# A finished slot's bank is copied one multiplication earlier in the first attention, and the output projection starts with its gain row already loaded and two column groups ahead of the halo's norm

## The chip, the cores and the metric

The program runs on all 8 cores of one Trainium2 chip, each working on its own part; no core waits for another inside the program. The metric is the device time of the slowest core, in microseconds (us), lower being better. The engines are called TensorE (PE in the profile; PEld is its weight load), VectorE (DVE), ScalarE (ACT), GpSimd (POOL) and SyncE (SP). In this kernel GpSimd and SyncE mostly issue transfers.

## The reference

One layer of a residual block on x of shape (4, 2048, 2048). Cut to what matters here:

```python
h = rmsnorm(x, g_attn_pre);  proj = h @ w_in          # q, k, v of 8 heads x 128, and latents
# first attention (stick breaking), for s < t:
#   A[t,s] = sigmoid(z_ts) * prod_(s<j<t) (1 - sigmoid(z_tj)),   o_sb = A @ v
# second attention: softmax over a chunk mask, 8 heads, low-rank q / kv:  o_mla
mixed = concat(rmsnorm(o_sb, g_out_sb), rmsnorm(o_mla, g_out_mla))
x = x + rmsnorm(mixed @ w_o, g_attn_post)
h = rmsnorm(x, g_ffn_pre)
u = causal_depthwise_conv(h @ w_up);  y = (gelu(gate) * val) @ w_down
x = x + rmsnorm(y, g_ffn_post)
```

## The kernel before, in words

Each core keeps 1024 rows of one batch element as its own and computes keys and values of the whole sequence. The program has five stages on the time axis: norms and first projections (to about 205 us), the first attention with the projections of the next head woven in (to about 592 us), the second attention (to about 766 us), the output projection with residual and norm (to about 911 us), then the up and the down projection. Every engine runs its own instructions strictly in the order in which they are written; semaphores (`wait_ge`, `then_inc`) tie the engines together, and nothing reorders at run time. A wait therefore holds all that is queued behind it on its engine.

**First attention.** A head has 20 steps; a step t handles two key blocks, c = 0 and c = 1, of two query slots (`pair_of`). The work of a step is spread over later ones: TensorE computes scores z (L861, L864); ScalarE takes EZ = exp(z) (L935) and SP = ln(1 + EZ) (L958); TensorE sums SP along the keys into banks 2 and 3 (`complete`, L874, and `cumulate`, L883); ScalarE takes EC (L951) of them; DVE multiplies Am = EZ x EC (L989); TensorE multiplies Am with v into bank 4 + c (`weigh`, L894). When a slot's last key block is done (`completes`: at the 12th and 16th step of a head for one bank, at the 20th for both), DVE copies the bank to `ob` (L976), after which TensorE may overwrite the bank (`s_oc`), ScalarE squares it (`sqh`, L944), and DVE scales it into `oT_sb` (L981). Between these, TensorE runs projections of the next head (L799, L801, L804) and DVE evacuates them (`finished`; L828, L831, L834).

**Output projection.** Its unit is a block of rows: first a halo of 16 rows (i = 0), then 8 blocks of 128. A block has four column groups n; a group's number is g = 4i + n, and it takes two products, of `oT_sb` and of `oT_ml` with `wo` (`o_half`, L1059), 8 matmuls each, in one of three pairs of banks, so group g waits for the sum of group g - 3. Per group ScalarE scales one product (`scaled`, L1434) and DVE adds the other (`summed`, L1551; for the halo L1539). Per block follow: `y_stat` on ScalarE (L1441 to L1445), `y_norm` on DVE with `gpost_b` (L1557), `residual` (L1563), `x_stat` (L1450 to L1454), `x_norm` with `gffn_b` (L1569). TensorE transposes the result two blocks later (`turn`, L1365), one quarter behind each group. The two gain rows are broadcast to 128 partitions by transfers that SP issues after the barrier ahead of this stage, and one semaphore counts both.

## Time and profile before

| | |
|---|---|
| median of the 2 timed runs | 1890.15 us |
| the two runs | 1740.46 and 2039.85 us |
| the profiled execution, as timed | 1744.12 us |
| its span (core 5, the slowest) | 1743.1 us |
| spans of all cores | 1732.3 to 1743.1 us |
| TensorE busy | 1671.5 us (96%) |
| DVE busy | 1118.0 us (64%) |
| ScalarE busy | 889.1 us (51%) |

The two timed runs lie far apart. The profiled execution stands beside the lower one, and all rows below are from it. Busy shares are averages over stages; a matmul's end is modelled, so that a busy TensorE can still be pipelined more densely.

### The profile page before, as it was taken

The page shows a single profiled execution, that of the slowest core. Times are in us where ns is not written, and L with a number is a line of the kernel's source. Part 1 is how long each engine was busy: PE and PEld are TensorE (multiplying, and loading weights), DVE is VectorE, ACT ScalarE, POOL GpSimd, SP SyncE. Part 2 cuts the span into 40 slices and gives each one's busy share as a digit, 9 for nine tenths or more (in the row PEclk, how much of TensorE's full clock was granted, in tenths as well). Part 3 has the DMA queues.
Part 4 walks back from the last instruction along what each step waited for, and adds up shares of the span by engine and source line. Part 5 has one row for each costly group of instructions (what it writes and reads, how often), then busy time and mean ns, then how long its engine had stood idle before and what let it go on. Part 6 is the DMA issues. An engine that isn't in the chain of part 4 may idle for free.

```text
span 1743.1 us, 39558 instructions; the slowest of 8 cores (1732.3 to 1743.1 us)
## 1 busy us (share of the span) xinstructions
PE 1671.5 (96%) x13706; PEld 1278.2 (73%) x13706; DVE 1118.0 (64%) x1610; ACT 889.1 (51%) x1552; POOL 133.7 (8%) x256
## 2 busy tenths in 40 slices
PE   5899999999999899989999999999999999999997
PEld 2467777777776677754468888888888888888843
DVE  5774244444446777646678878787878787665553
ACT  4542566666678666655665545454545453211121
POOL 0000000000000000000002111111111110000000
PEclk9999999999999999999999999999999999999999
DMA  9733202113002681035447878787877777537588
GB/s 235 221 56 59 33 14 42 26 26 50 14 14 37 90 128 19 9 69 153 146 122 96 87 85 85 86 86 86 86 86 86 86 88 120 92 49 127 86 191 268
DMA packets 52829, 154.11 MB, mean 88 GB/s; under 512 B 5888, under 2 KB 7440, under 8 KB 48528
## 3 DMA queue, kind: packets, MB, share of 16 engines
q0 software_dynamic: 37344, 97.02, 43.2%
q1 hardware_dynamic: 15296, 54.57, 10.2%
q8 instruction: 119, 1.95, 0.5%
q14 instruction: 70, 0.57, 0.1%
HBM read 231.78 MB, written 16.78 MB: 143 GB/s over the span
## 4 chain that ended last, share of the span: by engine, by line
PE 85%; DMA 6%; DVE 4%; issue 3%; ACT 2%; SPq 0%; DVEq 0%; ACTq 0%; POOLq 0%
PE psA L1675 22%; PE psB L1675 9%; PE psA L1993 8%; PE psB L799 6%; PE psB L804 4%; PE psA L1059 4%; PE psB L1993 3%; PE psB L801 3%; DMA xoB<-x1s 2%; PE psB L1059 2%; PE psA L1135 2%; DMA xa<-x_p 2%; PE psB L1171 2%; PE psA L861 2%; PE psB L894 2%
## 5 line engine op out<-in xcount | busy, mean ns | idle before, releaser
L989 DVE TENSOR_TENSOR Am<-EZ,EC 128x520 bf16<-128x520 f32 (+1 forms) x160 | 107.7, 673 | 194.3 <-ACT EC L951 194.2
L1675 PE MATMUL psA<-h2T,wu 128*128 128x260 f16 x1376 | 166.7, 274 | 2.7 <-ACT U3s L1821 2.5
L1675 PE MATMUL psA<-hsum,wsum 128*128 128x260 f16 x1376 | 166.5, 274 | 0.8 <-ACT U2s L1814 0.8
L1675 PEld LDWEIGHTS psA<-h2T,wu 128*128 128x128 f16 x1376 | 133.7, 97 | 21.8 <-issue 3.4
L1675 PEld LDWEIGHTS psA<-hsum,wsum 128*128 128x128 f16 x1376 | 134.2, 98 | 19.4 <-issue 1.1
L1321 POOL DMA_DIRECT2D wu<-wup_p x176 | 93.0, 535 | 633.6 <-PE psA L1675 243.8
L951 ACT ACTIVATE EC<-psA 128x520 f32<-128x520 f32 (+1 forms) x160 | 93.0, 582 | 85.7 <-PE psA L883 84.3
L799 PE MATMUL psB<-xT,wk 128*128 128x512 bf16 x448 | 115.9, 378 | 1.5 <-DVE kT L828 1.5
L1149 ACT ACTIVATE Pm<-psA 128x520 bf16<-128x520 f32 (+1 forms) x160 | 89.1, 558 | 51.7 <-PE psA L1136 33.3
L935 ACT ACTIVATE EZ<-psA 128x520 f32<-128x520 f32 (+1 forms) x160 | 93.2, 582 | 40.9 <-PE psA L864 20.1
L804 PE MATMUL psB<-wv,xT 128*128 128x256 bf16 x768 | 99.4, 272 | 0.0
L958 ACT ACTIVATE SP<-EZ 128x520 bf16<-128x520 f32 (+1 forms) x160 | 97.4, 609 | 0.2
L1824 ACT ACTIVATE cv<-psA 128x520 f32<-128x520 f32 x43 | 26.0, 605 | 132.3 <-PE psA L1675 132.3
L1868 DVE SCALAR_TENSOR_TENSOR Yg<-cg,gp_s,A0g 128x1032 f32<-128x1032 f32 x44 | 56.9, 1294 | 41.4 <-ACT A0g L1803 41.4
L1675 PE MATMUL psB<-hsum,wsum 128*128 128x260 f16 x688 | 83.3, 274 | 0.0
L1675 PE MATMUL psA<-hsum,wu 128*128 128x260 f16 x688 | 83.3, 274 | 0.0
L1675 PE MATMUL psB<-h2T,wsum 128*128 128x260 f16 x688 | 83.3, 274 | 0.0
L1803 ACT ACTIVATE A0g<-cg,gp_s 128x1040 f32<-128x1040 f32 x43 | 54.0, 1257 | 56.0 <-DVE cg L1860 56.0
L804 PEld LDWEIGHTS psB<-wv,xT 128*128 128x128 bf16 x768 | 73.0, 98 | 8.4
L1135 PE MATMUL psA<-qn,kn 128*128 128x260 bf16 (+1 forms) x320 | 75.9, 263 | 0.1
L1136 PE MATMUL psA<-qr,krT 128*128 128x260 bf16 (+1 forms) x320 | 76.0, 262 | 0.0
L1675 PEld LDWEIGHTS psB<-h2T,wsum 128*128 128x128 f16 x688 | 67.1, 98 | 9.1
(339 smaller groups left out, 3576.6 us busy)
## 6 DMA issues: line engine op xcount, KB each, us to landing
wu<-wup_p POOLq DMA_DIRECT2D x176, 256.0 KB, 7.7
xa<-x_p SPq DMA_DIRECT2D x32, 512.0 KB, 9.6
wo<-w_o POOLq DMA_DIRECT2D x4, 2048.0 KB, 18.5
xr<-x_own SPq DMA_DIRECT2D x8, 1024.0 KB, 8.6
x1s<-yv SPq DMA_DIRECT2D x8, 1024.0 KB, 5.9
wd_last<-wdn_last POOLq DMA_DIRECT2D x4, 1408.0 KB, 19.8
out<-y SPq DMA_DIRECT2D x14, 384.0 KB, 8.6
wd_c<-wdn_quarters POOLq DMA_DIRECT2D x3, 1408.0 KB, 12.5
```

What stands on the lines that cost most here:

```text
L799: r = mm(PS(b, 0, 512), wk[:, i, :], xT[:, i, n * 512:(n + 1) * 512], start=(i == 0), stop=(i == 15))
L804: r = mm(PS(b, 256 * (i // 16), 256 * (i // 16) + 256), xT[:, k, t * 128:(t + 1) * 128], wv[:, k, :], start=(k == 0), stop=(k == 15))
L935: act.activation(EZ[t % 4][:, :, lo:CH], psA[:, 0:2, lo:CH], AF.Exp).then_inc(s_ez, 1)
L951: act.activation(EC[:, :, lo:CH], psA[:, 2:4, lo:CH], AF.Exp).then_inc(s_ec, 1)
L958: act.activation(SPt[t % 3][:, :, lo:CH], EZ[t % 4][:, :, lo:CH], AF.Ln, bias=1.0).then_inc(s_spl, 1)
L989: dve.tensor_tensor(Am[i % 2][:, :, lo:CH], EZ[i % 4][:, :, lo:CH], EC[:, :, lo:CH], ALU.mult).then_inc(s_am, 1)
L1059: r = mm(PS(b, 0, 512), o_lhs(g, f, ORDER[i]), wo[:, 8 * g + f, n * 512:(n + 1) * 512], start=(f == 0), stop=(f == 7))
L1135: mm(PS(b, lo, CH), kn[i][:, kb * 128:(kb + 1) * 128], qn[i][:, s, lo:CH], start=True, stop=False)
L1149: act.activation(Pm[t % 3][:, :, lo:CH], psA[:, b:b + 2, lo:CH], AF.Exp, scale=SC_ML).then_inc(s_p, 1)
L1321: pool.dma_start(out=wu[ct % 2][j][:], in_=src).then_inc(s_wu[ct % 2][j % 2], 16)
L1675: r = mm(PS(b + s, 0, CH), weights[:, k, :], moving[:, k, s, 0:CH], start=(start and k == 0), stop=(k == 7), skip_group_check=True)
L1993: return mm(PS(b + tbl // 2, 256 * (tbl % 2), 256 * (tbl % 2) + 256), stationary[:, k, 128 * tbl:128 * tbl + 128], moving[:, k, :], start= ...
```

## The change

In the first attention DVE's copy of a finished bank moves from the start of step e + 4 into step e + 3, in front of that step's multiplication Am. Scaling into `oT_sb` stays in step e + 4.

For the projection, `gpost_b` gets its place and its load during the second attention: SP waits until the first attention's tiles are free, then issues it, and it counts on the semaphore of the mask load. After the barrier SP loads the halo's rows first, then `gffn_b`. GpSimd's first four weight loads wait until `gffn_b` has landed. For the first full block, ScalarE scales groups 0 and 1 before the halo's statistic, and DVE sums them before the halo's norm; group 2's sum follows the halo's residual and group 3's its x norm. The halo's norm waits for `gpost_b` alone, its x norm for `gffn_b`. From the third block (i = 2) on the order is as before.

```diff
@@ -673,6 +673,8 @@
     qr.append(AR.alloc("qr1", [128, 4, CHP], BF16))
     om = [AR.alloc(f"om{i}", [128, CH], F32) for i in range(2)]
     sqm = AR.alloc("sqm", [128, 4, CH], BF16)
+    gpost_b = AR.alloc("gpost_b", [128, D], F32)
+    s_gb2 = sem("ffn_row_loaded")
 
     chain_a = [(3, kb) for kb in range(15, -1, -1)] + [(0, kb) for kb in range(3, -1, -1)]
     chain_b = [(2, kb) for kb in range(11, -1, -1)] + [(1, kb) for kb in range(7, -1, -1)]
@@ -733,7 +735,7 @@
         return place
 
     place = unit_sched()
-    s_mml, s_wo = sem("mml_loaded"), sem("wo_loaded")
+    s_mml, s_wo = sem("mml_or_post_row_loaded"), sem("wo_loaded")
     s_wm = [sem(f"wm_loaded{i}") for i in range(2)]
     s_wuv, s_wuv1 = sem("wuv_or_wdp6_loaded"), sem("wuv1_or_wdp7_loaded")
     s_pj, s_pje = sem("proj_matmul"), sem("proj_evac")
@@ -965,21 +967,20 @@
 
         for t in range(NT + 4):
             e = t - 4
-            if e >= 0:
-                for c in completes(e):
-                    s = pair_of(e)[c][0]
-                    h = e // 20
-                    dve.wait_ge(s_f, e + 1)
-                    if ends[e][c] > 0:
-                        dve.wait_ge(s_oq[c], ends[e][c])
-                        dve.wait_ge(s_oe[c], ends[e][c])
-                    dve.tensor_copy(ob[:, c, :], PS(4 + c, 0, CH)).then_inc(s_oc[c], 1)
             finished(2 * t)
             if e >= 0:
                 for c in completes(e):
                     dve.wait_ge(s_oc[c], ends[e + 1][c])
                     dve.tensor_scalar(oT_sb[:, e // 20, pair_of(e)[c][0], :], ob[:, c, :], gp[:, GOSB + e // 20:GOSB + e // 20 + 1], None,
                                       ALU.mult).then_inc(s_oe[c], 1)
+            o = t - 3
+            if 0 <= o < NT:
+                for c in completes(o):
+                    dve.wait_ge(s_f, o + 1)
+                    if ends[o][c] > 0:
+                        dve.wait_ge(s_oq[c], ends[o][c])
+                        dve.wait_ge(s_oe[c], ends[o][c])
+                    dve.tensor_copy(ob[:, c, :], PS(4 + c, 0, CH)).then_inc(s_oc[c], 1)
             i = t - 2
             if 0 <= i < NT:
                 dve.wait_ge(s_ec, i + 1)
@@ -1276,6 +1277,17 @@
         dve.tensor_tensor(ssq[:, 1, 0:8], PSV(7, [[2, 8]]), ssq[:, 1, 0:8], ALU.add)
         dve.tensor_tensor(ssq[:, 1, 8:9], PS(7, 16, 17), ssq[:, 1, 8:9], ALU.add).then_inc(s_mue, 1)
 
+    def c_sp_rows():
+        sp.wait_ge(s_am, NT)
+        sp.wait_ge(s_spl, NT)
+        sp.wait_ge(s_c, NT)
+        sp.wait_ge(s_f, NT)
+        for c in range(2):
+            sp.wait_ge(s_oe[c], 16)
+            sp.wait_ge(s_oq[c], 16)
+        sp.dma_start(out=gpost_b[:], in_=bass.AP(grow, 0, [[0, 128], [1, D]])).then_inc(s_mml, 16)
+
+    c_sp_rows()
     c_pool()
     b_pe()
     c_pe()
@@ -1294,13 +1306,11 @@
 
     wu = [[AR.alloc(f"wu0_{j}", [128, 8, 128], F16) for j in range(4)]]
     h2T = AR.alloc("h2T", [128, 2, 16, 2, CH], F16)
-    gpost_b = AR.alloc("gpost_b", [128, D], F32)
     gffn_b = AR.alloc("gffn_b", [128, D], F32)
     xr = [AR.alloc(f"xr{i}", [128, D], F32) for i in range(2)]
     xnb = [AR.alloc(f"xnb{i}", [128, D], BF16) for i in range(2)]
     yv = [AR.alloc(f"yv{i}", [128, D], F32) for i in range(2)]
     tp = [AR.alloc(f"tp{i}", [128, 512], F32) for i in range(2)]
-    s_gb2 = sem("norm_rows_loaded")
     s_xr = [sem(f"xr_loaded{i}") for i in range(2)]
     s_x1 = [sem(f"x1_stored{i}") for i in range(2)]
     s_wu = [[sem(f"wu_front_loaded{i}"), sem(f"wu_back_loaded{i}")] for i in range(2)]
@@ -1321,9 +1331,6 @@
         pool.dma_start(out=wu[ct % 2][j][:], in_=src).then_inc(s_wu[ct % 2][j % 2], 16)
 
     def d_sp():
-        sp.dma_start(out=gpost_b[:], in_=bass.AP(grow, 0, [[0, 128], [1, D]])).then_inc(s_gb2, 16)
-        sp.dma_start(out=gffn_b[:], in_=bass.AP(grow, D, [[0, 128], [1, D]])).then_inc(s_gb2, 16)
-
         def load_x(i):
             tb = ORDER[i]
             src = x_halo.ap() if tb == 8 else x_own.ap()[tb * 128:(tb + 1) * 128, :]
@@ -1332,6 +1339,7 @@
             sp.dma_start(out=xr[i % 2][0:rows(i), :], in_=src).then_inc(s_xr[i % 2], 16)
 
         load_x(0)
+        sp.dma_start(out=gffn_b[:], in_=bass.AP(grow, D, [[0, 128], [1, D]])).then_inc(s_gb2, 16)
         for i in range(9):
             if i + 1 < 9:
                 load_x(i + 1)
@@ -1492,7 +1500,13 @@
                 act.activation(dst, src, AF.Copy).then_inc(s_h2A, 1)
 
         scaled_halo()
-        for i in range(1, 9):
+        scaled(1, 0)
+        scaled(1, 1)
+        y_stat(0)
+        scaled(1, 2)
+        x_stat(0)
+        scaled(1, 3)
+        for i in range(2, 9):
             y_stat(i - 1)
             scaled(i, 0)
             if i >= 2:
@@ -1589,26 +1603,26 @@
             dve.wait_ge(s_ox1, 10)
             dve.scalar_tensor_tensor(xnb[0][:, c], yv[0][:, c], rsA[:, 49:50], gffn_b[:, c], ALU.mult, ALU.mult).then_inc(s_xn, 1)
 
-        for i in range(9):
-            if i == 1:
-                dve.wait_ge(s_gb2, 32)
-            if i >= 1:
-                y_norm(i - 1)
-            if i == 0:
-                summed_halo()
-            elif i < 9:
-                summed(i, 0)
-            if i >= 1:
-                residual(i - 1)
-            if 1 <= i < 9:
-                summed(i, 1)
+        summed_halo()
+        summed(1, 0)
+        summed(1, 1)
+        dve.wait_ge(s_mml, 32)
+        y_norm(0)
+        residual(0)
+        summed(1, 2)
+        dve.wait_ge(s_gb2, 16)
+        x_norm(0)
+        summed(1, 3)
+        for i in range(2, 9):
+            y_norm(i - 1)
+            summed(i, 0)
+            residual(i - 1)
+            summed(i, 1)
             if i == 3:
                 halo_masked()
-            if i >= 1:
-                x_norm(i - 1)
-            if 1 <= i < 9:
-                summed(i, 2)
-                summed(i, 3)
+            x_norm(i - 1)
+            summed(i, 2)
+            summed(i, 3)
         dve.wait_ge(s_om2, 36)
         h_sum(0, 0)
         h_sum(2, 0)
@@ -1725,6 +1739,7 @@
             dve.wait_ge(s_hs, hsum_no(1, s))
             dve.tensor_tensor(out, hq(1, 0)[:, :, s, :], hsum[:, 1, :, s, :], ALU.subtract).then_inc(s_hs, 1)
 
+    pool.wait_ge(s_gb2, 16)
     for j in range(4):
         pool_load_wu(0, j)
     d_sp()
@@ -2356,7 +2371,7 @@
                 yh = y_unit(tb, h)
                 dve.tensor_tensor(yh, yh, gfp_b[:, 768 * h:768 * h + 768], ALU.mult).then_inc(s_yg, 1)
 
-        dve.wait_ge(s_gb2, 48)
+        dve.wait_ge(s_gb2, 32)
         dve.wait_ge(s_fq, fq_no("c12", 2))
         for tb in range(4):
             gain(tb)
```

In the rows of order below, a row is one instruction (or several alike, xN) with its line, its operation, the tile it writes and those it reads. DVE in the first attention, around the 16th step of the first head, before:

```order
L989 TENSOR_TENSOR Am_48_1900<-EZ_45_1897,EC_1898 128x520
L989 TENSOR_TENSOR Am_47_1899<-EZ_39_1891,EC_1898 128x520
L834 CAST vv_35_1887<-psB 128x512
L976 COPY ob_1901<-psB 128x260
L981 TENSOR_SCALAR oT_sb_1889<-ob_1901,gp_s 128x260
L989 TENSOR_TENSOR Am_48_1900<-EZ_40_1892,EC_1898 128x520
```

The same place in the changed kernel:

```order
L990 TENSOR_TENSOR Am_48_1900<-EZ_45_1897,EC_1898 128x520
L983 COPY ob_1901<-psB 128x260
L990 TENSOR_TENSOR Am_47_1899<-EZ_39_1891,EC_1898 128x520
L836 CAST vv_35_1887<-psB 128x512
L974 TENSOR_SCALAR oT_sb_1889<-ob_1901,gp_s 128x260
L990 TENSOR_TENSOR Am_48_1900<-EZ_40_1892,EC_1898 128x520
```

The copy of the bank moved ahead of one multiplication and one evacuation; the scaling stayed.

DVE at the start of the output projection, from the halo's sums on, with what each row waits for, before:

```order
L1539 SCALAR_TENSOR_TENSOR yv0_89_13394<-psA,rso,tp0_91_13396 16x512 [waits o_sb_scaled] x3
L1557 SCALAR_TENSOR_TENSOR yv0_89_13394<-yv0_89_13394,rsA,gpost_b_83_13388 16x2048 [waits norm_rows_loaded,y_rsqrt]
L1551 SCALAR_TENSOR_TENSOR yv1_90_13395<-psA,rso,tp0_91_13396 128x512 [waits o_sb_scaled]
L1563 TENSOR_TENSOR yv0_89_13394<-yv0_89_13394,xr0_85_13390 16x2048 [waits y_normed,xr_loaded0]
L1551 SCALAR_TENSOR_TENSOR yv1_90_13395<-psB,rso,tp1_92_13397 128x512 [waits o_sb_scaled]
L1569 SCALAR_TENSOR_TENSOR xnb0_87_13392<-yv0_89_13394,rsA,gffn_b_84_13389 16x2048 [waits x1_rsqrt,x1_ready]
L1551 SCALAR_TENSOR_TENSOR yv1_90_13395<-psA,rso,tp0_91_13396 128x512 [waits o_sb_scaled]
L1551 SCALAR_TENSOR_TENSOR yv1_90_13395<-psA,rso,tp1_92_13397 128x512 [waits o_sb_scaled]
```

The same place in the changed kernel:

```order
L1553 SCALAR_TENSOR_TENSOR yv0_89_13403<-psA,rso,tp0_91_13405 16x512 [waits o_sb_scaled] x3
L1565 SCALAR_TENSOR_TENSOR yv1_90_13404<-psA,rso,tp0_91_13405 128x512 [waits o_sb_scaled]
L1565 SCALAR_TENSOR_TENSOR yv1_90_13404<-psB,rso,tp1_92_13406 128x512 [waits o_sb_scaled]
L1571 SCALAR_TENSOR_TENSOR yv0_89_13403<-yv0_89_13403,rsA,gpost_b_78_1930 16x2048 [waits mml_or_post_row_loaded,y_rsqrt]
L1577 TENSOR_TENSOR yv0_89_13403<-yv0_89_13403,xr0_85_13399 16x2048 [waits y_normed,xr_loaded0]
L1565 SCALAR_TENSOR_TENSOR yv1_90_13404<-psA,rso,tp0_91_13405 128x512 [waits o_sb_scaled]
L1583 SCALAR_TENSOR_TENSOR xnb0_87_13401<-yv0_89_13403,rsA,gffn_b_84_13398 16x2048 [waits ffn_row_loaded,x1_rsqrt,x1_ready]
L1565 SCALAR_TENSOR_TENSOR yv1_90_13404<-psA,rso,tp1_92_13406 128x512 [waits o_sb_scaled]
```

Two sums stand ahead of the halo's norm instead of behind it, and the residual now follows the norm directly.

SP's issues from the mask load on, before:

```order
L776 DMA mskm_1907<-mml 128x1320 [waits proj_matmul]
L1324 DMA gpost_b_13388<-grow 128x2048 [waits phase_barrier]
L1325 DMA gffn_b_13389<-grow 128x2048
L1332 DMA xr_85_13390<-x_halo 16x2048
L1332 DMA xr_86_13391<-x_own 128x2048
```

The same in the changed kernel:

```order
L778 DMA mskm_1907<-mml 128x1320 [waits proj_matmul]
L1288 DMA gpost_b_1930<-grow 128x2048 [waits weights,softplus,cum_matmul,av_matmul,osb_scaled0,osb_squared0,osb_scaled1,osb_squared1]
L1339 DMA xr_85_13399<-x_halo 16x2048 [waits phase_barrier]
L1342 DMA gffn_b_13398<-grow 128x2048
L1339 DMA xr_86_13400<-x_own 128x2048
```

The load of the first gain row moved ahead of the barrier, and the second gain row behind the halo's rows.

## Rows read from the trace of the kernel before

**Rows 1.** All cores: span and mean granted TensorE clock.

```profile
core 5: 1743.1 us, clock 0.994
...
core 7: 1732.3 us, clock 0.996
```

**Rows 2.** What TensorE waited for, whole span: us, times, longest.

```profile
PE psA L1059 <- DVE yv L1551: 7.7, 1, 7.7
...
PE psB L894 <- DVE ob L976: 7.1, 9, 0.9
...
PE psB L1365 <- DVE xnb L1590: 1.1, 1, 1.1
```

**Rows 3.** Timeline, first attention, 16th step: start, us, engine, instruction, [idle before <- releaser].

```profile
232.76 0.39 PE L894 MATMUL psB<-Am,vv 128*128 128x260 bf16 x2
...
233.85 0.70 DVE L989 TENSOR_TENSOR Am<-EZ,EC 128x520 bf16<-128x520 f32 x1 [1.83 <-ACT EC L951]
...
234.56 0.60 ACT L935 ACTIVATE EZ<-psA 128x520 f32<-128x520 f32 x1 [0.35 <-DVE Am L989]
235.07 0.42 DVE L976 COPY ob<-psB 128x260 f32<-128x260 f32 x1
235.58 0.42 ACT L944 ACTIVATE sqh<-ob 128x260 bf16<-128x260 f32 x1 [0.42 <-DVE ob L976]
...
235.63 0.33 PE L894 MATMUL psB<-Am,vv 128*128 128x130 bf16 x2 [0.89 <-DVE ob L976]
...
235.91 0.59 ACT L951 ACTIVATE EC<-psA 128x520 f32<-128x520 f32 x1
...
236.66 0.70 DVE L989 TENSOR_TENSOR Am<-EZ,EC 128x520 bf16<-128x520 f32 x1 [0.72 <-ACT EC L951]
```

**Rows 4.** Timeline of the same head's 20th step.

```profile
242.70 0.38 PE L894 MATMUL psB<-Am,vv 128*128 128x260 bf16 x2
...
243.57 0.43 DVE L989 TENSOR_TENSOR Am<-EZ,EC 128x260 bf16<-128x260 f32 x1 [0.88 <-ACT EC L951]
```

**Rows 5.** Timelines at the projection's start: core 5's DVE, ScalarE, TensorE; core 7's DVE.

```profile
772.95 3.08 DVE L1539 SCALAR_TENSOR_TENSOR yv<-psA,rso,tp 16x512 f32<-16x512 f32 x4 [2.71 <-ACT tp L1427]
784.18 2.34 DVE L1557 SCALAR_TENSOR_TENSOR yv<-yv,rsA,gpost_b 16x2048 f32<-16x2048 f32 x1 [8.15 <-DMA gffn_b<-grow]
...
787.22 2.27 DVE L1563 TENSOR_TENSOR yv<-yv,xr 16x2048 f32<-16x2048 f32 x1
...
792.44 2.34 DVE L1569 SCALAR_TENSOR_TENSOR xnb<-yv,rsA,gffn_b 16x2048 bf16<-16x2048 f32 x1 [2.29 <-ACT rsA L1454]
...
798.99 2.35 DVE L1557 SCALAR_TENSOR_TENSOR yv<-yv,rsA,gpost_b 128x2048 f32<-128x2048 f32 x1 [2.88 <-ACT rsA L1445]
...
776.12 1.91 ACT L1441 ACTIVATE xnb<-yv 16x2048 bf16<-16x2048 f32 x1 [1.15 <-DVE yv L1539]
...
778.84 0.69 ACT L1434 ACTIVATE tp<-psA,rso 128x512 f32<-128x512 f32 x1
...
789.58 1.91 ACT L1450 ACTIVATE xnb<-yv 16x2048 bf16<-16x2048 f32 x1 [9.48 <-DVE yv L1563]
...
777.90 1.89 PE L1059 MATMUL psA<-wo,oT_ml 128*128 128x512 bf16 x8
787.45 3.57 PE L1059 MATMUL psA<-wo,oT_sb 128*128 128x512 bf16 x8 [7.66 <-DVE yv L1551]
...
796.97 0.25 PE L1365 MATMUL psB<-cbf_s,xnb 16*128 16x16 bf16 x4
...
777.81 2.34 DVE L1557 SCALAR_TENSOR_TENSOR yv<-yv,rsA,gpost_b 16x2048 f32<-16x2048 f32 x1 [5.21 <-DMA gffn_b<-grow]
```

**Rows 6.** Transfers of 740 to 900 us: size, median us from issue to landing.

```profile
gffn_b<-grow SPq DMA_DIRECT2D x1, 1024.0 KB, 13.3
```

**Rows 7.** Two stretches of core 5; the last three numbers: granted clock, DMA share, GB/s.

```profile
787.40:793.20 5.80, 5.75 (x15) 2.08 (x16) 3.51 (x3) 3.13 (x5) 0.00 (x0) 0.55 1.00 224
...
926.70:929.00 2.30, 2.28 (x21) 2.03 (x22) 1.76 (x3) 0.01 (x1) 0.00 (x0) 1.00 1.10 182
```

## The prediction, made before the changed kernel was run

> **What bounds the kernel now.** I looked at the cores first [rows 1]: core 5 is the slowest, the page is its page, and its span of 1743.1 us stands against 1744.12 us for that execution as timed, so about 1 us lies outside the span. Of the two timed runs one agrees with that within 0.3% (1740.46 us) and the other took 2039.85 us; their median, 1890.15 us, describes neither. I work against 1744.12 us, and expect a repeated measurement to fall between a result worked from it and one worked from 1740.46 us. TensorE is busy for 96% of the span, so I read next what TensorE waits for [rows 2]. Two of its waits are touched by the change: 7.7 us once, in front of the output projection's groups, for the DVE line that sums them (L1551), and 7.1 us in nine waits of up to 0.9 us in the first attention, for the DVE copy that empties a finished slot's bank (L976). Outside them nothing that the change touches holds TensorE. So no gain can come from less work, only from these 14.8 us and the slower clock that follows the long wait.
>
> **First attention, the copy one multiplication earlier.** Each head completes slots at its 12th, 16th and 20th step, in all 24 places with 32 copies. Only at the 16th step does TensorE stand, and in the last head, whose work between the products differs, briefly at the 12th too. The timeline of one such place [rows 3] reads: the last product of the slot starts at 232.76 and ends at 233.15; DVE is idle until the multiplication Am at 233.85; then come an evacuation of vv and only at 235.07 the copy, 0.42 long; ScalarE waits for it with the square (0.42 idle), and TensorE with the next product, 0.89 idle, until 235.63. In the new order the copy stands in front of Am. It can start about 0.1 after the product, at 233.25, and ends at 233.67, inside DVE's 1.83 us of idleness: the move costs nothing there. If the wait for EC were shorter than now by over 0.2 us, the copy would push Am instead.
>
> What does TensorE get of the 0.89? It cannot simply run on. The scores of the next step need EZ (ends 235.16), and the next product but one needs the following Am (236.66), which follows EC (235.91), which on ScalarE follows the square. With the copy early, ScalarE goes from EZ to the square at 235.1 and to EC at about 235.45, so EC, Am and the product behind it come 0.4 to 0.5 us earlier, not 0.89. TensorE's own work between the two products (four short scores, four long projections, four short sums, about 1.7 us) would let it arrive earlier than that, so ScalarE's chain is the one that is late next. I take 0.5 us at each of the six full places, 0.45 at the seventh and about 0.5 together at the two small waits of the last head: 4.0 us. The bounds are 7.1 us (all of [rows 2], if the chain has slack I don't see) and 0 (if ScalarE gives none of it back).
>
> At the 20th step two copies (0.76 us) go in front of Am. There the product ends at 243.08 and Am starts at 243.57 [rows 4], so the copies end near 243.95 and Am is about 0.4 us late. Queued behind Am is TensorE's next product, but that one needs the two copies as well, and before they ended at about 244.7; now Am ends at 244.4. I cost it at nothing; if it counted, it would be 8 places by 0.4, 3.2 us of loss. At the 12th step the rows read as at the 16th without the wait: nothing either way. The end of the stage has the last copies in front of a last value evacuation, worth a few tenths in either direction; I leave it at 0.
>
> **The gain row's load.** SP's wait before the new load of gpost_b has nothing behind it on SP until the projection, since mskm is already issued there. The load of 1 MB falls into the second attention, where TensorE waits for no transfer. The Pool queue's four weight loads now wait for gffn_b; they are read only after the projection, over 100 us later. Both cost nothing.
>
> **Start of the projection.** In the profile [rows 5] the sums of the 16 halo rows end at 776.03. ScalarE takes the statistic (776.12, done before 778.84), then DVE stands 8.15 us for gffn_b and begins the norm of the halo at 784.18: its wait names both gain rows, though it reads only gpost_b. Behind this norm on DVE is the sum of the first column group, between the norm and the residual, which TensorE needs for its fourth group; hence TensorE's 7.66 us. The new order removes the wait for gffn_b and puts two sums ahead of the norm. Walking the new order with the same durations: ScalarE first scales two groups, 0.6 each (0.69 less the overlap), 776.12 to 777.3; statistic to norm 2.86 (as 789.58 to 792.44), so the norm at 780.2; 2.34 for it, about 0.2 for the residual that now directly depends on it, 2.27 for the residual: 785.0; statistic, x norm at 787.9; it ends at 790.3; last sum of the block 0.73: 791.0; next statistic, 2.9: the second block's norm at 793.9. Before it was at 798.99. This chain is **5.1 us** earlier. The new load order puts the halo's rows in front of gffn_b, and even if gffn_b takes its old 13.3 us [rows 6] from 771.2, it is there at 784.5, before 787.9.
>
> TensorE itself: its fourth and fifth groups run at once behind 777.90 and end at 786.7, with no wait for sums (777.6 and 778.3 are early enough). Then comes the transpose of the halo, which needs the x norm's end at 790.3: a **new wait of 3.6 us** where the transpose before stood at 796.97 with 2.2 us to spare. Groups go on at about 790.6 against 797.2, 6.6 us earlier.
>
> So TensorE gains 6.6 and the chain 5.1. Which counts? From block to block both go at nearly the same pace, and at the end of the stage TensorE waits 1.1 us for the last x norm [rows 2]: the chain closes the stage. I take 5.1 us. From there the work is dense on TensorE and DVE and should only move. On the other cores the same holds with other sizes: core 7 waited only 5.21 us for gffn_b [rows 5], so it gains about 2.9 us less, but its span was 10.8 us below core 5's [rows 1], and core 5 stays the one that counts.
>
> **Sum.** 4.0 + 5.1 = 9.1 us. From 1744.12 that is 1735.0; from 1740.46 it is 1731.4. I forecast 1734 us.
>
> **Rivals.** (a) The clock falls in the new wait. After the 7.66 us wait the granted clock was 0.55 for 5.8 us, while at 926.7, right behind a wait of 2.5 us, it was 1.00 [rows 7]; the new wait of 3.6 us lies between these. At the lower level TensorE did the 16 products from 787.45 in about 5.8 us instead of 3.5, so it would lose some 2.3 us: 6.6 becomes 4.3, less than the chain's 5.1. The gain is then 8.3 us, 1736 us. The Trainium skill (TensorE: Matmul & The Clock Gate, Part 1: The HAM clock gate) says that the clock is set by how busy TensorE has lately been, that idleness brings it to half, and that the same kernel can meet it differently from run to run. By that rule this rival is to be expected on some cores; the trace agrees as to the long wait.
>
> (b) The first attention returns nothing: EC's chain through ScalarE is already the pace. For it: ScalarE's idle time at these places is only 0.42 us, half of TensorE's. Against it: ScalarE's idle time is itself caused by the copy. Gain 5.1: 1739 us (1735 from the lower run).
>
> (c) Everything counts: 7.1 in the first attention and TensorE's 6.6 in the projection, if the chain's steps overlap better than I walked them. Gain 13.7: 1730 us, 1727 from the lower run. Against it stands the 1.1 us wait at the end.
>
> (d) Slower. DVE waits in order: if the slot's last product ends late, the copy holds Am, and with it ScalarE's next EC and TensorE's product. All copies on the path cost 8 x (0.42 + 0.42 + 0.76) = 12.8 us, which less 5.1 makes 7.7 us slower, 1752 us. It begins to decide where the product ends less than 0.42 us ahead of EC's end. In [rows 3] it is 0.70 ahead of Am, so it fails at two of three places, and at the third [rows 4] the delay is covered. The order shown for both kernels says that the moves are real, so I give nothing to a change that doesn't happen.
>
> **Chances.** Forecast (gain 7.5 to 11) 0.52; (a) 0.12; (b) 0.17; (c) 0.10; (d) 0.04; other 0.05. The range of 8 in 10 reaches from (c) at the lower run, 1727, to a gain of only 3 us, 1741. A measurement of this kernel can tell about 2% (35 us) from no change, and none of the cases reaches that; what is left for either side is a mistake in how runs compare.
>
> **What would show it.** In the changed profile: the nine waits L894 for ob gone, with the square's idle time; at the 20th step Am some 0.4 us later after the product; DVE's 8.15 us wait for gffn_b gone; TensorE waiting once for 3 to 4 us in front of the first transpose rather than 7.7 in front of a group; the second block's norm some 17.8 us after the halo sums end, where it was 23.0; the last wait for xnb longer than 1.1 us, near 2.5. If that last wait is gone or the first transpose is not waited for, my chain is wrong. If the first attention's stage shrinks by under 1 us, (b) holds.

## The result

| | before | changed |
|---|---|---|
| median of the timed runs | 1743.99 us (8 runs) | 1735.19 us (9 runs) |
| their range, outliers left out | 1740.46 to 1744.73 us | 1732.52 to 1738.84 us |
| ratio, outliers left out | | 0.9952, 95% interval 0.9941 to 0.9963 |
| span of the profiled execution's slowest core | 1743.1 us (core 5) | 1734.4 us (core 3) |

The change makes the kernel 8.8 us faster, 6.5 to 10.3 by the interval of the ratio; the forecast was 1734 us with 1727 to 1741. A run far above the others of its kernel, as the 2039.85 us of before, is left out of the ratios, of the ranges and, further down, of the medians.

The slowest core is another one now, core 3, so I compare stages by marks that every core has. The view of one line gives the first and the last start of its instructions. Three marks are enough: the first EZ of the first attention, the first sum of the halo, and the first half of the last x norm, the place where the projection closes. On core 5 of the kernel before:

```profile
L935 ACT ACTIVATE EZ<-psA x160: 377/605/610, 185.2 to 583.1; 128x520 f32<-128x520 f32 x144, 128x260 f32<-128x260 f32 x16
...
L1539 DVE SCALAR_TENSOR_TENSOR yv<-psA,rso,tp x4: 737/743/755, 773.0 to 775.3; 16x512 f32<-16x512 f32 x4
...
L1590 DVE SCALAR_TENSOR_TENSOR xnb<-yv,rsA,gffn_b x2: 1280/1282/1285, 909.6 to 910.8; 128x1024 bf16<-128x1024 f32 x2
```

and on core 3 of the changed kernel:

```profile
L937 ACT ACTIVATE EZ<-psA x160: 378/603/605, 184.4 to 578.0; 128x520 f32<-128x520 f32 x144, 128x260 f32<-128x260 f32 x16
...
L1553 DVE SCALAR_TENSOR_TENSOR yv<-psA,rso,tp x4: 739/743/755, 767.0 to 769.3; 16x512 f32<-16x512 f32 x4
...
L1604 DVE SCALAR_TENSOR_TENSOR xnb<-yv,rsA,gffn_b x2: 1279/1282/1285, 899.8 to 901.0; 128x1024 bf16<-128x1024 f32 x2
```

From the first EZ to the halo's sum: 773.0 - 185.2 = 587.8 us before, 767.0 - 184.4 = 582.6 after, **5.2 us** less. From there to the last x norm: 136.6 before, 132.8 after, **3.8 us** less on this core. In front of the first mark core 3 is 0.8 us earlier, behind the last one 1.1 us longer (834.6 against 833.5), and 0.8 + 5.2 + 3.8 - 1.1 is the 8.7 us between the spans. The attention's piece varies by 0.5 us among the cores of before (587.4 to 587.9) and by 0.3 among those of the changed kernel. The start in front of it lies anywhere from 182 to 187 us in both. The last piece varies from 829 to 835 us in both: on the cores above 831, either the granted clock fell behind a TensorE wait of 2.1 to 2.5 us at 916 to 927 us, or TensorE waited a further 1.3 to 2.3 us between 1668 and 1679 us, or both; on the other cores neither happened. Nothing of the change stands there. The projection's piece was 133.3 to 136.8 us on the cores before (median 136.4) and is 131.4 to 131.7 on seven of them now, 132.8 on core 3.

TensorE's waits in the changed kernel, as [rows 2] had them (us, times, longest):

```profile
PE psB L1373 <- DVE xnb L1583: 3.6, 1, 3.6
PE psB L896 <- DVE Am L990: 3.4, 8, 0.7
...
PE psA L863 <- ACT EZ L937: 1.6, 6, 0.3
...
PE psB L1373 <- DVE xnb L1604: 1.1, 1, 1.1
```

The nine waits for the copy are gone, and so is the 7.7 us wait. In their place stand waits for Am (1.8 us in 6 before), six waits for EZ that were not there, and one of 3.6 us for the halo's x norm. The last wait, 1.1 us for the last x norm, is what it was.

The 16th step of the first head, the counterpart of [rows 3]:

```profile
232.03 0.39 PE L896 MATMUL psB<-Am,vv 128*128 128x260 bf16 x2
...
232.52 0.43 DVE L983 COPY ob<-psB 128x260 f32<-128x260 f32 x1 [1.23 <-PE psB L896]
...
233.11 0.70 DVE L990 TENSOR_TENSOR Am<-EZ,EC 128x520 bf16<-128x520 f32 x1 [0.17 <-ACT EC L953]
...
233.82 0.60 ACT L937 ACTIVATE EZ<-psA 128x520 f32<-128x520 f32 x1 [0.36 <-DVE Am L990]
234.06 0.33 PE L896 MATMUL psB<-Am,vv 128*128 128x130 bf16 x2
234.32 0.41 ACT L946 ACTIVATE sqh<-ob 128x260 bf16<-128x260 f32 x1
...
234.67 0.22 PE L863 MATMUL psA<-qT,kT 128*128 128x130 bf16 x1 [0.27 <-ACT EZ L937]
```

The copy fits into DVE's idle time with 0.17 us to spare before Am. TensorE's product no longer waits, but 0.6 us later its next scores wait 0.27 us for EZ: of the 0.89 us, some 0.6 come through. At the 20th step the copies do push Am:

```profile
241.43 0.38 PE L896 MATMUL psB<-Am,vv 128*128 128x260 bf16 x2
...
242.06 0.77 DVE L983 COPY ob<-psB 128x260 f32<-128x260 f32 x2 [0.64 <-PE psB L896]
...
242.74 0.42 DVE L990 TENSOR_TENSOR Am<-EZ,EC 128x260 bf16<-128x260 f32 x1
```

Am starts 1.31 us behind the product, where it was 0.87 before [rows 4].

The projection's start, DVE and then TensorE, the counterpart of [rows 5]:

```profile
766.98 3.08 DVE L1553 SCALAR_TENSOR_TENSOR yv<-psA,rso,tp 16x512 f32<-16x512 f32 x4 [2.71 <-ACT tp L1435]
...
774.07 2.34 DVE L1571 SCALAR_TENSOR_TENSOR yv<-yv,rsA,gpost_b 16x2048 f32<-16x2048 f32 x1 [1.72 <-ACT rsA L1453]
...
781.81 2.34 DVE L1583 SCALAR_TENSOR_TENSOR xnb<-yv,rsA,gffn_b 16x2048 bf16<-16x2048 f32 x1 [2.28 <-ACT rsA L1462]
...
787.69 2.35 DVE L1571 SCALAR_TENSOR_TENSOR yv<-yv,rsA,gpost_b 128x2048 f32<-128x2048 f32 x1 [2.88 <-ACT rsA L1453]
...
784.29 0.25 PE L1373 MATMUL psB<-cbf_s,xnb 16*128 16x16 bf16 x4 [3.57 <-DVE xnb L1583]
784.48 3.59 PE L1060 MATMUL psA<-wo,oT_sb 128*128 128x512 bf16 x8
787.86 3.12 PE L1060 MATMUL psA<-wo,oT_ml 128*128 128x512 bf16 x8
```

The last two rows are the group behind the new wait. Its 16 products take from 784.48 to 790.92, 6.4 us, where the same number took 3.5 us just before the wait. The granted clock says why (core 3; the last three numbers are clock, DMA share, GB/s):

```profile
784.20:786.00 1.80, 1.71 (x8) 0.77 (x9) 0.61 (x1) 1.09 (x1) 0.00 (x0) 0.50 0.22 91
786.00:788.00 2.00, 2.00 (x6) 0.74 (x5) 0.31 (x1) 1.82 (x5) 0.00 (x0) 0.50 0.00 0
```

Behind the 3.57 us wait TensorE was granted the lower of its two levels, 1.2 GHz, for 6.8 us on this core, from just before the wait ended. On the other seven it came back sooner: on core 0 the group takes 784.88 to 790.13, 5.3 us.

### The profile page after: what moved, and what is told of

It reads as the page before. It is cut to its first block, busy times and chain, and to the rows that moved or that the text cites. A ratio compares the mean times of both kernels' runs of the same rounds, so it can differ in the third digit from the quotient of the medians.

```text
span 1734.4 us, 39568 instructions; the slowest of 8 cores (1724.5 to 1734.4 us)
## 1 busy us (share of the span) xinstructions
PE 1671.4 (96%) x13706; PEld 1278.6 (74%) x13706; DVE 1118.8 (65%) x1610; ACT 885.4 (51%) x1552; POOL 133.6 (8%) x256
## 4 chain that ended last, share of the span: by engine, by line
PE 84%; DMA 6%; DVE 4%; ACT 2%; issue 2%; SPq 0%; DVEq 0%; ACTq 0%; POOLq 0%
PE psA L1689 22%; PE psB L1689 9%; PE psA L2008 8%; PE psB L801 6%; PE psB L806 5%; PE psA L1060 4%; PE psB L803 3%; PE psB L2008 3%; DMA xoB<-x1s 2%; PE psB L1060 2%; PE psA L1136 2%; PE psA L863 2%; DMA xa<-x_p 2%; PE psB L1172 2%; PE psA L407 2%
## 5 line engine op out<-in xcount | busy, mean ns | idle before, releaser
L937 ACT ACTIVATE EZ<-psA 128x520 f32<-128x520 f32 (+1 forms) x160 | 93.0, 581 | 41.3 <-PE psA L866 20.9
L1689 PEld LDWEIGHTS psA<-hsum,wu 128*128 128x128 f16 x688 | 67.2, 98 | 9.3
```

The lines of the kernel that those rows point to most:

```text
L937: act.activation(EZ[t % 4][:, :, lo:CH], psA[:, 0:2, lo:CH], AF.Exp).then_inc(s_ez, 1)
L1689: r = mm(PS(b + s, 0, CH), weights[:, k, :], moving[:, k, s, 0:CH], start=(start and k == 0), stop=(k == 7), skip_group_check=True)
```

## The experiments

A and P are of the profiled execution, medians over its 8 cores: A is from the first EZ to the first halo sum, P from there to the last x norm. The time is the median of the timed runs. The ratio is that of the times to runs of the kernel before on the same chip; these had a median of 1745.21 us beside a1 to a4, 1743.79 beside b1 to b4 and 1743.34 beside c1 to c3, so times of different groups are better compared by their ratios.

| kernel | A, us | P, us | time, us | ratio (95%) |
|---|---|---|---|---|
| before | 587.6 | 136.4 | 1743.99 | 1 |
| changed | 582.5 | 131.6 | 1735.19 | 0.9952 (0.9941 to 0.9963) |
| a1 copy alone | 582.4 | 135.4 | 1739.74 | 0.9956 (0.9923 to 0.9990) |
| a2 copy at the 16th step alone | 582.8 | 135.4 | 1740.91 | 0.9968 (0.9928 to 1.0007) |
| a3 changed, copy behind Am | 584.4 | 131.6 | 1738.30 | 0.9965 (0.9917 to 1.0012) |
| a4 changed, square behind EC | 581.3 | 131.7 | 1735.00 | 0.9931 (0.9900 to 0.9962) |
| b1 new loads alone | 587.8 | 130.9 | 1738.70 | 0.9974 (0.9964 to 0.9985) |
| b2 new order of groups alone | 588.3 | 136.2 | 1743.72 | 0.9989 (0.9965 to 1.0013) |
| b3 changed, transpose later | 582.5 | 130.8 | 1733.28 | 0.9937 (0.9920 to 0.9955) |
| b4 changed, wait filled | 582.4 | 130.8 | 1732.55 | 0.9934 (0.9913 to 0.9956) |
| c1 copy and loads | 582.5 | 130.8 | 1733.05 | 0.9941 (0.9927 to 0.9956) |
| c2 copy, loads, square behind EC | 581.3 | 130.8 | 1732.41 | 0.9939 (0.9926 to 0.9952) |
| c3 changed, weight loads not held | 582.4 | 131.6 | 1732.06 and 1732.64 | none from two runs |

The times of one kernel spread by up to 6 us from run to run, with an outlier now and then (1761.01 us in a3), so differences of one or two microseconds are read from A and P. A repeats within a few tenths on most cores, but some cores stand 1 to 2 us above the rest: two in b1, four in b2, three in a4 and one in c2. P is less even wherever the clock falls, as shown below.

**a1, the early copy alone** (before, with the copy block moved):

```diff
-                for c in completes(e):          # at the start of step t, e = t - 4
-                    ...
-                    dve.tensor_copy(ob[:, c, :], PS(4 + c, 0, CH)).then_inc(s_oc[c], 1)
             ...
+            o = t - 3                           # in front of Am of step t
+            if 0 <= o < NT:
+                for c in completes(o):
+                    ...
+                    dve.tensor_copy(ob[:, c, :], PS(4 + c, 0, CH)).then_inc(s_oc[c], 1)
```

> The kernel before with the early copy alone; loads and projection as before. Measured from the first EZ of a core to its first halo sum, the kernel before takes 587.6 us and the changed one 582.5. If the two halves of the change are independent, this kernel takes 582.5 us there, the projection (first halo sum to last x norm) stays at 136.4 us, and the time falls by 5.1 us, to 0.997 of before. If part of what the early copy gives is taken back when the gain rows are waited for (rival), the time falls by less, about 3 us.

A fell by 5.2 us, as in the changed kernel (5.1): the two halves of the change are independent. P stayed about where it was (132.7 to 137.6 us here, 133.3 to 136.8 before), since the wait for both gain rows is still there.

**a2, only the 16th step's copy early:**

```diff
-                for c in completes(e):
+                for c in completes(e):
+                    if e % 20 == 15:
+                        continue                # copied in front of Am, as in a1
```

> The kernel before with the copy moved at the 16th step of each head alone; at the 12th and 20th it stays where it was. My theory (only the 16th step is waited for): about 4.2 of the 5.1 us, since the short wait at the last head's 12th step and the end of the stage keep their price. Rival (the copies at the 12th and 20th steps give something too, by freeing ScalarE's squares): under 3.5 us. Rival in the other sense (the 20th step's copies push Am by 0.4 us, a loss): more than 5.1 us.

A fell by 4.8 of the 5.2 us. So the eight 16th steps carry the gain, 0.6 us each, and the 12th and 20th steps with the end of the stage give 0.3 to 0.4 us, neither a loss. The ratio alone couldn't have told.

**a3, the copy directly behind Am:**

```diff
-            (copy of step t - 3)
             ...
                 dve.tensor_tensor(Am[i % 2][:, :, lo:CH], ...).then_inc(s_am, 1)
+            (copy of step t - 3)
```

> The changed kernel with the copy directly behind Am instead of in front of it, still ahead of the evacuation. By the row, Am ends about 0.1 us before the copy could start, so the bank is free some 0.4 us later than with the copy in front, yet before EZ ends. My theory (ScalarE is late next, TensorE's wait does not count in full): the first attention's stage grows by under 0.1 us a place, under 1 us in all. Rival (TensorE's waits count in full): 0.3 us at 9 places, 2.5 to 3 us more.

A grew by 1.9 us: both theories missed. TensorE's waits (core 7 of this kernel) show two costs where I had thought of one:

```profile
PE psB L896 <- DVE ob L990: 2.9, 8, 0.7
PE psA L863 <- DVE vv L836: 2.2, 6, 0.4
```

The product waits for the copy again, about 0.3 us in the full heads. And the copy now stands in front of the evacuation of vv, which ends the next head's projections: the next scores wait for that evacuation, 0.37 us where they waited 0.27 us for EZ. Comparing every EZ of the two kernels, the stage falls back by 0.24 us at the start of each of five heads, 1.2 of the 1.9 us; the rest comes in the last two. It isn't enough to free the bank early; what the copy is put in front of has a reader of its own.

**a4, the square behind EC and SP on ScalarE:**

```diff
             act.activation(EZ[t % 4]...)
-            (square of a slot completed in step t - 4)
             ...
                 act.activation(SPt[t % 3]..., AF.Ln, bias=1.0).then_inc(s_spl, 1)
+            (square of a slot completed in step t - 4)
```

> The changed kernel with ScalarE's square of a finished slot behind EC and SP of its step instead of in front of EC. My theory says that at the 16th step EC follows the square, and Am and TensorE's product follow EC: without the square in front EC comes 0.3 to 0.4 us earlier, so the stage shrinks by up to 8 x 0.35 = 2.8 us. Rival (TensorE's own work is next, some 0.1 us behind the chain): under 1 us. Slower if the square behind SP delays the next EZ: up to 8 x 0.8 us.

A fell by 1.2 us, between the two (581.2 to 581.4 on five cores; 582.1 to 583.3 on the other three, which I leave open). Step by step over all EZ of core 0, the starts of the second to the sixth head come 0.1 us or less earlier each, 0.3 in all; the starts of the last two heads 0.3 each. At most of the full heads, then, the chain of square, EC and Am was not what held TensorE: its scores waited for EZ, and EZ for Am (0.27 and 0.36 us in the rows of the 16th step above). Why the last two heads differ, and where the rest of the 1.2 us lies, I did not trace.

**b1, the new loads alone** (ScalarE and DVE in the order of before; the two waits split as in the change):

```diff
-        scaled(1, 0); scaled(1, 1); y_stat(0); scaled(1, 2); x_stat(0); scaled(1, 3)
-        for i in range(2, 9):
+        for i in range(1, 9):
             y_stat(i - 1)
```

> The kernel before with the new loads alone: the first gain row during the second attention, the halo's rows ahead of the second gain row, the Pool loads behind it; copy and order of groups as before. The halo's norm then starts as soon as its statistic is there, 5 to 7 us after the first halo sum instead of 8 to 12. TensorE's fourth group waits for the first column sum behind the norm: about 2.2 us in place of 7.7. The first transpose is then waited for little. My theory (the wait for the gain row was the larger part): projection of 131 to 133 us from first halo sum to last x norm, before 136.4. Rival (the reordering brings it): above 135 us.

P is 130.8 or 130.9 us on every core, 5.5 less than before and 0.7 less than in the changed kernel. TensorE stands 2.39 us for the first column's sum, then on core 1 twice 0.4 us:

```profile
781.58 1.89 PE L1061 MATMUL psA<-wo,oT_sb 128*128 128x512 bf16 x8 [2.39 <-DVE yv L1560]
...
789.05 0.24 PE L1374 MATMUL psB<-cbf_s,xnb 16*128 16x16 bf16 x4 [0.41 <-DVE xnb L1578]
789.71 1.89 PE L1061 MATMUL psA<-wo,oT_sb 128*128 128x512 bf16 x8 [0.42 <-DVE yv L1560]
```

On core 1 its 8 products take 1.89 us behind all three: the clock stays at its higher level. On cores 0 and 2 it did not. The stretch behind the 2.39 us wait, on core 0 and on core 1:

```profile
781.00:784.30 3.30, 3.28 (x8) 1.19 (x9) 2.72 (x2) 1.14 (x1) 0.00 (x0) 0.50 1.08 177
781.60:785.00 3.40, 3.40 (x16) 1.53 (x17) 2.68 (x2) 1.29 (x1) 0.00 (x0) 1.00 1.02 127
```

P is the same on both. b1 changes several things at once: the place and time of the first row's load, the wait split in two, the halo's rows ahead of the second row, the held weight loads. Which of them P needs was not tested one by one. In the trace of before (core 5) SP issued the load of gpost_b at 770.39, and sizes and times to landing were:

```profile
gpost_b<-grow SPq DMA_DIRECT2D x1, 1024.0 KB, 6.7
...
xr<-x_halo SPq DMA_DIRECT2D x1, 128.0 KB, 13.5
```

So gpost_b was there at 777.1, before the statistic (778.8): the norm stood for gffn_b, by the shared wait, and not for the row that it reads. Splitting the wait and loading the halo's rows first, with gpost_b loaded where it was, is an untested rival to the early load.

**b2, the new order of groups alone** (loads as before, one wait for both rows ahead of the halo's norm):

> The kernel before with the new order of ScalarE and DVE alone, the loads as before. The halo's norm still waits for both rows, about 11 us after the first halo sum on most cores; then x norm 10 us later. TensorE does two more groups ahead and waits about 7 us in front of the first transpose, followed by the lower clock. My theory: within 1.5 us of before in the projection (135 to 137 us from first halo sum to last x norm, 136.4 before). Rival (the two early groups count in full): 132 to 133 us.

P 136.2 us, nothing gained. It lies between 132.5 and 138.3 us on the cores, 133.3 and 136.8 before. On core 0 TensorE ran its two further groups and then stood 8.63 us in front of the first transpose. The early groups only move TensorE's wait from one instruction to another, as long as the chain of norms starts late.

**b3, the halo's first transpose one group later**, and **b4, the wait filled with matmuls:**

```diff
                 o_half(1, i, n).then_inc(s_om2, 1)
+                if i == 2 and n < 2:            # b3
+                    if n == 1:
+                        turn(0, [0, 1])
+                elif i >= 2:
-                if i >= 2:
                     turn(i - 2, [n])
```

```diff
                 o_half(1, i, n).then_inc(s_om2, 1)
+                if i == 2 and n == 0:           # b4: 16 x 512 columns, results used nowhere
+                    for _ in range(2):
+                        for f in range(8):
+                            mm(PS(6, 0, 512), o_lhs(1, f, ORDER[1]), wo[:, 8 + f, 0:512], ...)
                 if i >= 2:
                     turn(i - 2, [n])
```

> The changed kernel with TensorE's transpose of the halo's first quarter behind the block's second group instead of its first, so that TensorE works through the 3.57 us in which it waited for the halo's x norm. If TensorE is what closes the projection: the wait (3.6) and the slow clock behind it (2.7 to 2.9) go, until DVE's chain of norms is met; TensorE stood 3.4 us behind the second block's norm against 1.9 in the kernel before, with some 2 us of room more, so 2.5 to 3.5 us shorter than the changed kernel's 131.6. If DVE's chain closes it, as I predicted: no change, 131.6 us, and the wait moves to later transposes.

> The changed kernel with 16 additional matmuls of 512 columns in front of the first transpose, into the bank that this transpose then overwrites; their result is used nowhere. They take 3.46 us, about what TensorE waits there. If the lower clock comes from the wait, the granted clock stays at 1.00 and the next 16 products take 3.5 us instead of 6.4. TensorE closes the projection: up to 2.9 us shorter than the changed kernel (128.7 instead of 131.6). DVE's chain closes it: unchanged at 131.6, with the last wait for xnb grown from 1.1 to near 4 us.

Both end at 130.8 us on every core (b4: 130.9 on one), the same floor as b1. b4 changes nothing for DVE's chain, and its TensorE starts the next group no earlier than in the changed kernel; it only keeps the clock (core 0 of b4, timeline and granted clock):

```profile
781.54 3.62 PE L1364 MATMUL psB<-wo,oT_ml 128*128 128x512 bf16 x16
785.27 0.24 PE L1377 MATMUL psB<-cbf_s,xnb 16*128 16x16 bf16 x4
785.44 1.90 PE L1060 MATMUL psA<-wo,oT_sb 128*128 128x512 bf16 x8
```

```profile
784.30:787.70 3.40, 3.28 (x19) 1.45 (x18) 1.49 (x2) 1.82 (x2) 0.00 (x0) 1.00 0.41 172
```

That is worth 0.8 us in P on most cores, and 2 us on a core like core 3. Its last wait for the x norm grew from 1.1 to 1.9 us: now DVE's chain closes the projection, and any further time saved on TensorE is waited away. b3 took the first wait away and met the chain two groups later: 2.07 us for a column's sum. The floor is the chain of statistic, norm, residual, statistic and norm from the halo to the last block.

**The clock, core by core.** The runs with the same waits settle what the clock costs even without b4. "Fell" means that the granted clock went to 0.50 at the wait in question.

| TensorE's wait | kernels | cores whose clock fell | P on these, us | P on the others, us |
|---|---|---|---|---|
| 3.57 us | changed, a3, a4, c3 | 28 of 32 | 131.4 to 132.9 | 130.7 to 130.8 |
| 2.39 us | b1, c1, c2 | 8 of 24 | 130.8 to 130.9 | 130.8 to 130.9 |
| 2.07 us | b3 | 6 of 8 | 130.7 to 130.8 | 130.8 |
| none, filled | b4 | 0 of 8 | | 130.7 to 130.9 |

Of the 28 cores, 19 ran at the lower level for 3.4 us, and their P is 131.4 to 131.7; nine ran so for 6.8 us, and theirs is 132.5 to 132.9. One of the four whose clock stayed up is core 0 of a3, behind its 3.57 us wait:

```profile
788.80:792.40 3.60, 3.60 (x20) 1.50 (x17) 0.72 (x2) 2.93 (x5) 0.00 (x0) 1.00 0.00 0
```

There the changed order of groups reaches the floor too. So the early groups in themselves neither gain nor lose against b1's order; but with them a fall of the clock behind the 3.57 us wait lengthens the stage. Behind the shorter waits of b1, c1, c2 and b3 it does not: TensorE still has time to spare there.

**c1, copy and loads without the new order,** and **c2, with the square moved as well:**

> The early copy and the new loads, with the order of ScalarE and DVE in the projection as in the kernel before (no column groups ahead). From the runs so far: 582.5 us from first EZ to first halo sum and 130.9 us in the projection, 0.7 less than the changed kernel, since TensorE waits 2.4 us instead of 3.57 and its clock stays up. If the two early groups are needed after all: above 131.6 us.

> The same with the square behind EC and SP. From the runs so far: 581.2 us from first EZ to first halo sum, 130.9 us in the projection, so about 2 us less than the changed kernel: 0.994 of the kernel before, or slightly under.

c1 does what b1 said: it is simpler than the changed kernel and no slower, 0.7 us better in P; the intervals of the ratios (0.9941 and 0.9952) overlap. The reason that I had given, that its clock stays up, was wrong: it fell on five of its eight cores, and P is the same there. c2 adds the 1.2 us in A; its time, 1732.41 us with all five runs between 1732.17 and 1732.78, is the lowest median, its ratio not to be told from c1's.

**c3, the weight loads not held back** (the Pool queue's wait for `gffn_b` taken out; nothing depends on it):

> The changed kernel without the Pool queue's wait for gffn_b: its four weight loads start together with gffn_b. My prediction says that gffn_b may take its old 13.3 us without being late for the halo's x norm, so nothing changes: 131.6 us in the projection. Rival (the loads share the transfer engines and the halo's rows or gffn_b come late): the halo's residual or x norm waits for a transfer, and the projection takes 132.5 us or more.

P is 131.6 us. gffn_b landed 9.0 us after its issue instead of 6.8 (core 3 of both; 10.7 on core 2), at 775.2 on core 2, still ahead of its reader at 781.55. Two runs are too few for a ratio; by the stage the hold is worth nothing here.

## Why the prediction was right, and where it was wrong

**First attention, 4.0 us predicted, 5.2 measured.** The mechanism was right: the 16th step's waits vanish, and TensorE gets back only part of the 0.89 us. The size per place was too small, because I had named the wrong successor. By the EZ rows (core 5 before, core 3 now) the six full places gave 0.54 to 0.59 each, 3.5 in all where I had 3.0; the seventh 0.8 for 0.45; the last head 0.9 for 0.5. I let EC, behind the square, decide; in the full heads it is EZ that is late next (0.27 us at each of six heads), held by Am, and a4 shows the square worth 0.1 or less at five of them. In the last head, from the last EZ to the halo's sum, 0.8 us were gained, of which a2's copy gives 0.5.

**The 20th step: right.** Am comes 0.44 us later behind its product, 0.4 predicted, and a1 is no slower than a2 (A 582.4 and 582.8): no one waits for it. **12th step: right** in that nothing is lost.

**The loads: right** in costing nothing, as c3 shows for the hold of the Pool queue.

**The chain at the projection's start: right.** From the first halo sum, predicted and measured: the halo's norm 7.2 and 7.09 us; its x norm 14.9 and 14.83; the second block's norm 20.9 and 20.71; TensorE's new wait 3.6 and 3.57. The residual that now follows its norm directly cost 0.17 us of idleness.

**"The chain closes the stage, 5.1 us": this step failed.** I took the last wait of 1.1 us as proof that DVE's chain closes the projection, and forecast that it would grow to about 2.5. It stayed at 1.06. In that place ScalarE has the evacuations of TensorE's transposes and a copy of its first up products in front of the last statistic, so the wait also lasts when TensorE is the late one; it is tied to TensorE's own arrival. The trace of before (core 5) showed it already:

```profile
904.67 1.10 ACT L1492 ACTIVATE h2T<-psB 128x512 f16<-128x512 bf16 x2 [2.22 <-PE psB L1365]
905.67 0.60 ACT L1512 ACTIVATE cg<-psA 128x520 f32<-128x520 f32 x1
...
906.15 1.06 ACT L1472 ACTIVATE xnb<-yv 128x1024 bf16<-128x1024 f32 x1
```

ScalarE waited 2.22 us for TensorE's transposes and went from there to the statistic without a pause. In b4 (core 0) the second half of the same statistic waits for DVE instead:

```profile
896.68 1.06 ACT L1488 ACTIVATE xnb<-yv 128x1024 bf16<-128x1024 f32 x1 [0.71 <-DVE yv L1602]
```

The clock then decided. **Rival (a) took place**: the group behind the new wait took 5.3 us on core 0 and 6.4 on core 3; the same group takes 3.6 on core 0 of a3, where the clock stayed up. Of TensorE's 6.6 us lead that leaves 3.8 on core 3, where P fell by 3.8 against core 5 of before, and 4.9 on core 0, where it is 5.2 below its own value before. Where nothing lowers the clock (b4, and four of the 32 cores with the same wait) P is 130.8: without the slow stretch the chain does close the stage. My reading of [rows 7], that the clock holds behind a wait of 2.5 us, was one case: core 0 of the same execution had a wait of 2.51 us in the same place and the clock at 0.50 from 926.9 on. The Trainium skill (TensorE: Matmul & The Clock Gate, Part 1: The HAM clock gate), cited for this rival, says that idleness brings the clock to half and that the same kernel can meet it differently from run to run; the traces agree, core by core: behind the same 3.57 us wait the slow stretch covered 7 or 8 products on seven cores of the changed kernel and 14 on core 3, and there was none on four cores of a3 and a4.

The term of 5.1 us was nearly met nonetheless on the median core (136.4 to 131.6, 4.8 us), partly since the chain's floor lies lower than I walked it: 130.8 where my sum from core 5 gives 131.5. **Sum:** 9.1 predicted, 8.8 measured, of an attention term 1.2 too small and a projection term 1.3 too large on the core that sets the end. That the total agreed this well is luck in good part: the two errors cancelled. By its time the changed kernel lies between the forecast, 1734 us, and rival (a)'s 1736.

**The core that counts: wrong.** I argued that core 5 stays the slowest. It was core 3, with 132.8 us in P and a late end (834.6 us), and in other runs of the changed kernel it was others. In the kernel before, too, core 5 was the slowest in only 3 of the 51 runs that are kept beside the experiments and counted in their ratios: one execution does not tell which core is the slow one.

Not foreseen at all: that the early column groups are useless once the norms start early. They let TensorE run ahead into one long wait of 3.57 us, behind which the clock fell on 28 of 32 cores and the stage grew; b1 and c1 end at the floor on all cores without them.

## What to carry to other kernels

When a wait is removed, ask what the freed engine reads next and give it only the time until that; here 0.6 of 0.89 us. Work brought forward for a waiting engine does not shorten the chain behind it: it joins short waits into one long one, and here that one mostly cost clock as well, while the new loads and waits alone brought all of the projection's gain. Before a load is moved, look whether it was late or only waited for together with another. A short wait at the end of a stage does not say which of two engines is late; lengthen or shorten one of them to see.

## What the runs showed of the hardware that I had not expected

The length of a wait alone did not tell at which of its two levels, 2.4 or 1.2 GHz, TensorE ran behind it: the granted clock fell on 28 of 32 cores behind 3.57 us, on 8 of 24 behind 2.39 us and on 6 of 8 behind 2.07 us. It fell on none of 8 where the 3.57 us were filled with products whose results nothing reads (b4). In the changed kernel the slow stretch cost 1.4 to 2.9 us over 16 products, against the cores where the clock stayed up. On core 3 the clock was down 0.8 us before the wait ended; on core 5 of c1 it went down 1.3 us after TensorE had gone on. The transposes of 16 rows right behind the wait did not end it.

A DVE copy of a 128 x 260 PSUM tile that directly follows its last product starts 0.49 us after the start of the last two products, 0.1 us after their modelled end.
